# Modulation weights of the first norm as four column groups, with the first gate and up blocks between them

## What was changed

The 1024 by 2048 modulation weights of the first norm are loaded as four groups instead of four steps. A group holds the full depth and 256 columns of the shift and 256 of the scale, so that it makes two chunks of the normalised input ready. The groups have buffers of their own, and the first gate block is loaded between groups 0 and 1, the first up block between groups 1 and 2. The gate block's low part is now made by GpSimd. VectorE turns and adds each group's modulation, then makes the two chunks' rows; TensorE multiplies the chunks 0 to 3 of gate and up between the groups, and chunks 4, 5 and 6, 7 behind them. The identity is loaded first, by SyncE; eight products on zeros stand ahead of the first transposition; the modulation step within a pair stands between gate and up instead of ahead of gate.

```diff
@@ -51,14 +51,13 @@
 W_FF2, W_DN2 = 62, 84
 
 ADA_PRO = 4
-ADA_RING = 2
+GROUP = 256
+WARM = 8
 
 
 def stream_plan():
     plan = []
     ada = lambda c: [("ada", c, 0), ("ada", c, 1)]
-    for c in range(ADA_RING):
-        plan += ada(c)
     for i in range(NPAIR):
         plan += [("w", W_FF1 + 2 * i)] + ada(ADA_PRO + i) + [("w", W_FF1 + 2 * i + 1)]
...
@@ -253,6 +252,7 @@
         alo = place("alo", [P, FC, T], F32R, r)
         sil = place("sil", [P, 2, T], where=r)
         act = place("act", [P, 2, T], where=r)
+        yst_at = r[0]
         yst = place("yst", [P, 2, D], where=r)
         ysts = place("ysts", [TS, D], where=r)
 
@@ -261,7 +261,9 @@
         xtoks = place("xtoks", [TS, D], where=r)
         rows = place("rows", [NROWS, P], where=r)
         crow = place("crow", [CROWS, P], where=r)
-        early = [place(f"early{h}", [P, UNIT], where=r) for h in range(2 * (ADA_PRO - ADA_RING))]
+        group = [place(f"group{g}", [P, 2, KC, GROUP], where=r) for g in range(2)]
+        r = [yst_at]
+        group += [place(f"group{g}", [P, 2, KC, GROUP], where=r) for g in range(2, ADA_PRO)]
 
         r = [region]
...
@@ -503,19 +506,23 @@
                 s = slot_of(key)
                 sp.dma_start(raw[s][:, :].rearrange("p (k n) -> p k n", k=KC), ff_block(w, i)).then_inc(s_raw[s], 16)
 
-            def load_early(c):
-
-                for half in range(2):
-                    e = 2 * (c - ADA_RING) + half
-                    sp.dma_start(early[e][:, :], ada_src(0, 2 * c + half)).then_inc(s_early[e], 16)
-
+            def load_group(g):
+
+                for part in range(2):
+                    c0 = part * D + g * GROUP
+                    sp.dma_start(group[g][:, part, :, :], km(A["w_ada"])[:, :, c0:c0 + GROUP]).then_inc(s_group[g], 16)
+
+            sp.dma_start(const[:, 0:P], A["consts"][:, 0:P]).then_inc(s_ident, 16)
             sp.dma_start(xtok[:, :, :], A["x_prompt"][0].rearrange("(a p) d -> p a d", p=P)).then_inc(s_x, 16)
             sp.dma_start(xtoks[:, :], A["x_sample"][:, 0, :]).then_inc(s_x, 16)
-            for c in range(ADA_RING):
-                for half in range(2):
-                    load_ada(0, c, half, ("ada", c, half))
-            for c in range(ADA_RING, ADA_PRO):
-                load_early(c)
+            load_group(0)
+            load_ff(gate_w[0], 0, ("w", W_FF1))
+            load_group(1)
+            load_ff(up_w[0], 0, ("w", W_FF1 + 1))
+            load_group(2)
+            load_group(3)
+            for half in range(2):
+                load_ada(1, 0, half, ("ada", ADA_PRO, half))
 
             def ff1_step(i, first, sc, q, d):
 
@@ -524,7 +531,6 @@
                 load_ada(sc, q, 1, ("ada", ADA_PRO + first, 1), d)
                 load_ff(up_w[0], i, ("w", W_FF1 + 2 * first + 1), 2 * d)
 
-            ff1_step(0, 0, 1, 0, 0)
             with sp.Fori(0, 2) as o:
                 for q in range(3):
@@ -593,8 +599,21 @@
         @block.gpsimd
         def _(pool):
             late = CW["dist"][0]
-            pool.dma_start(const[:, 0:late], A["consts"][:, 0:late]).then_inc(s_const, 16)
-
+            pool.dma_start(const[:, P:late], A["consts"][:, P:late]).then_inc(s_const, 16)
+
+            def lo(n, t):
+
+                key = ("w", n)
+                s = slot_of(key)
+                pool.wait_ge(s_raw[s], landed(key))
+                pool.wait_ge(s_hi, half_done(n, t))
+                if half_done(n, t) > 1:
+                    pool.wait_ge(s_lo, half_done(n, t) - 1)
+                nc.gpsimd.tensor_tensor(half_view(wlo[n % 2], key, t), half_view(raw[s], key, t), half_view(whi[n % 2], key, t).bitcast(F32),
+                                        ALU.subtract).then_inc(s_lo, 1)
+
+            for t in range(2):
+                lo(W_FF1, t)
             pool.wait_ge(s_sil, 1)
             pool.dma_start(const[:, late:NCONST], A["consts"][:, late:NCONST]).then_inc(s_const_late, 16)
...
@@ -715,13 +725,18 @@
             nc.scalar.activation(misc[:, 4:6], bank[:, 6, 0:2], ACT.Exp).then_inc(s_lamexp, 1)
             for cb in range(4):
                 squares(cb, s_xfirst, cb // 2 + 1)
+            hi(W_FF1, 0)
             row_root(0)
-            norm_hi(0, 0, 1)
-            hi(W_FF1, 0)
             hi(W_FF1, 1)
-            norm_hi(0, 1, KC)
+            norm_hi(0, 0, 4)
             hi(W_FF1 + 1, 0)
-            ff_turn(0, W_FF1, 0, 0, 0)
+            hi(W_FF1 + 1, 1)
+            norm_hi(0, 4, KC)
+            silu(0, W_FF1, 0)
+            hi(W_FF1 + 2, 0)
+            hi(W_FF1 + 2, 1)
+            hi(W_FF1 + 3, 0)
+            act_hi(0, 0)
             with a.Fori(1, NPAIR - 1) as i:
                 ff_turn(i, W_FF1, 0, 1, i - 1)
@@ -961,7 +976,7 @@
                 n = 16 if sc < ADAS - 1 else 8
                 v.wait_ge(s_ada, min(4 * sc + 4, ADAC))
                 dve.transpose(adaT[:, 0:32 * n], bank[:, 4 + sc % 2, 0:32 * n]).then_inc(s_adaT, 1)
-                v.wait_ge(s_adaT, sc + 1)
+                v.wait_ge(s_adaT, sc)
                 b = par[:, R_BADA + 16 * sc:R_BADA + 16 * sc + n].unsqueeze(2).broadcast_to([P, n, 9])
                 dve.tensor_tensor(mod[:, 16 * sc:16 * sc + n, :], adaT[:, 0:32 * n].rearrange("p (t m) -> p t m", t=n)[:, :, 0:9], b, ALU.add).then_inc(s_mod, 1)
@@ -975,7 +990,47 @@
                 v.wait_ge(s_var, t + 1)
                 dve.reciprocal(rstd[:, 0, :], rstd[:, 0, :]).then_inc(s_rstd, 1)
 
-            def norm_rows(t, weights=None):
+            def mod_group(g):
+
+                v.wait_ge(s_ada, g + 1)
+                turned = adaT[:, P * g:P * g + P]
+                ch.link(dve.transpose(turned, bank[:, 4 + 3 * (g % 2), 0:P]))
+                chunks = lambda ap: ap.rearrange("p (s c) m -> p s c m", s=2)[:, :, 2 * g:2 * g + 2, :]
+                b = chunks(par[:, R_BADA:R_BADA + 2 * KC].unsqueeze(2)).broadcast_to([P, 2, 2, 9])
+                ch.link(dve.tensor_tensor(chunks(mod[:, 0:2 * KC, :]), turned.rearrange("p (s t m) -> p s t m", s=2, t=2)[:, :, :, 0:9], b, ALU.add))
+                sc = mod[:, KC + 2 * g:KC + 2 * g + 2, :]
+                gain = par[:, R_N1 + 2 * g:R_N1 + 2 * g + 2].unsqueeze(2).broadcast_to([P, 2, 9])
+                ins = dve.scalar_tensor_tensor(out=sc, in0=sc, scalar=1.0, in1=gain, op0=ALU.add, op1=ALU.mult)
+                if g < ADA_PRO - 1:
+                    ch.link(ins)
+                else:
+                    ins.then_inc(s_mod, 1)
+                    v.wait_ge(s_mod, 1)
+
+            def group_rows(g):
+
+                c0 = 2 * g
+                pair = slice(c0, c0 + 2)
+                ws = work[:, pair, TP:T]
+
+                def scaled(c):
+                    dve.scalar_tensor_tensor(out=work[:, c, 0:TP], in0=x[:, c, 0:TP], scalar=mod[:, KC + c, 0:1], in1=rstd[:, 0, 0:TP],
+                                             op0=ALU.mult, op1=ALU.mult).then_inc(s_h, 1)
+
+                scaled(c0)
+                ch.link(dve.tensor_tensor(ws, x[:, pair, TP:T], rstd[:, 0:1, TP:T].broadcast_to([P, 2, TS]), ALU.mult))
+                ch.link(dve.tensor_tensor(ws, ws, mod[:, KC + c0:KC + c0 + 2, 1:9], ALU.mult))
+                ch.link(dve.tensor_tensor(ws, ws, mod[:, pair, 1:9], ALU.add))
+                ch.link(dve.tensor_copy(hhi[:, pair, TP:T], ws))
+                ch.link(dve.tensor_tensor(hlo[:, pair, TP:T], ws, hhi[:, pair, TP:T].bitcast(F32), ALU.subtract))
+                scaled(c0 + 1)
+                for c in (c0, c0 + 1):
+                    v.wait_ge(s_h, c + 1)
+                    v.wait_ge(s_hhi, c + 1)
+                    dve.scalar_tensor_tensor(out=hlo[:, c, 0:TP], in0=work[:, c, 0:TP], scalar=mod[:, c, 0:1], in1=hhi[:, c, 0:TP].bitcast(F32),
+                                             op0=ALU.add, op1=ALU.subtract).then_inc(s_hlo, 1)
+
+            def norm_rows(t):
 
                 v.wait_ge(s_rstd, t + 1)
...
@@ -1061,13 +1113,23 @@
             ch.link(dve.tensor_scalar(misc[:, 6:7], misc[:, 6:7], -LAM_INIT, None, ALU.add))
 
             ch.link(dve.tensor_scalar(misc[:, 7:8], C("coeflam"), misc[:, 6:7], C("coef1"), ALU.mult, ALU.add))
+            mod_group(0)
             variance(0)
-            mod_add(0)
-            v.wait_ge(s_mod, 1)
-            coefficients(0, R_N1)
-            norm_rows(0, W_FF1)
+            v.wait_ge(s_rstd, 1)
+            group_rows(0)
+            mod_group(1)
+            group_rows(1)
+            v.wait_ge(s_lo, half_done(W_FF1, 1))
             lo(W_FF1 + 1, 0)
-            ff_turn(0, W_FF1, 0, 0, 0, 0)
+            lo(W_FF1 + 1, 1)
+            for g in range(2, ADA_PRO):
+                mod_group(g)
+                group_rows(g)
+            lo(W_FF1 + 2, 0)
+            lo(W_FF1 + 2, 1)
+            lo(W_FF1 + 3, 0)
+            act_mul(0, W_FF1, 0)
+            act_lo(0, 0)
             with v.Fori(1, 4) as i:
                 ff_turn(i, W_FF1, 0, 0, 1, i - 1)
@@ -1471,6 +1530,19 @@
                                      start=(kc == 0), stop=(kc == KC - 1))
```

(82 more changed lines are left out.)

## The program it belongs to

```python
def decoder_layer(x, c, lp, lam_init, attend):
    B, T, _ = x.shape
    mod = (jax.nn.silu(c) @ lp["w_ada"] + lp["b_ada"]).reshape(B, 1, N_MOD, D_MODEL)
    sh1, sc1, g1, sh2, sc2, g2, sh3, sc3, g3 = [mod[:, :, i] for i in range(N_MOD)]
    h = rms_norm(x, lp["norm_ffn1"]) * (1.0 + sc1) + sh1
    x = x + 0.5 * g1 * swiglu(h, lp["ffn1_w_gate"], lp["ffn1_w_up"], lp["ffn1_w_down"])
    h = rms_norm(x, lp["norm_mix"]) * (1.0 + sc2) + sh2
    proj = h @ lp["w_in"]
    ...
    x = x + g2 * mixed
    h = rms_norm(x, lp["norm_ffn2"]) * (1.0 + sc3) + sh3
    x = x + 0.5 * g3 * swiglu(h, lp["ffn2_w_gate"], lp["ffn2_w_up"], lp["ffn2_w_down"])
```

## Where the time went without the edit

| | |
|---|---|
| median of 3 runs | 799.55 us (794.65 to 800.98) |
| span of the profiled execution | 795.6 us |
| PE busy | 734.1 us (92%) |
| DVE busy | 479.9 us (60%) |
| ACT busy | 320.7 us (40%) |
| POOL busy | 116.6 us (15%) |
| moved by DMA | 209.53 MB, mean 263 GB/s |

### One profiled run, no edit

The page is one execution under the profiler, slowest core; times in us unless marked ns, Lnnn a source line. Parts: engine busy times, 40 slices in busy tenths (PEclk is TensorE's granted clock), DMA queues, the critical chain, the costliest instruction groups (busy, mean ns, idle before and its releaser), DMA issues.

```text
span 795.6 us, 17085 instructions
## 1 busy us (share of the span) xinstructions
PE 734.1 (92%) x6610; PEld 651.1 (82%) x6610; DVE 479.9 (60%) x684; ACT 320.7 (40%) x515; POOL 116.6 (15%) x167
## 2 busy tenths in 40 slices
PE   5689999999999898988868999999969999999997
PEld 2369898899999798977855667669969999999997
DVE  1635444545444699989997645677765555464452
ACT  1434334334333453333223534455445344344431
POOL 0000000000000300876873332300000000000000
PEclk9799999999999999999998999999989999999999
DMA  9979998988495893999999999964535565655430
GB/s 353 378 242 343 302 323 288 327 292 268 141 308 181 313 384 116 342 406 401 409 404 330 396 407 336 357 231 155 164 102 159 162 190 176 187 168 195 158 113 28
DMA packets 116520, 209.53 MB, mean 263 GB/s; under 512 B 6714, under 2 KB 100186, under 8 KB 104162
## 3 DMA queue, kind: packets, MB, share of 16 engines
q1 hardware_dynamic: 109024, 172.05, 62.4%
q0 software_dynamic: 7200, 36.44, 11.8%
q10 hardware_dynamic: 226, 0.10, 0.1%
HBM read 205.31 MB, written 3.24 MB: 262 GB/s over the span
## 4 chain that ended last, share of the span: by engine, by line
PE 72%; DVE 11%; DMA 9%; SPq 3%; issue 2%; ACT 2%; ACTq 0%; DVEq 0%
PE bank L1420 19%; PE bank L1421 18%; PE bank L1422 18%; DMA kvA<-in_cache_k_moba 3%; PE bank L1470 3%; DMA early<-in_w_ada 3%; PE bank L1775 3%; PE bank L1664 2%; SPq L434 2%; DMA raw<-in_w_in 2%; PE bank L1735 1%; DVE kvA L1141 1%; DVE kvB L1141 1%; DMA raw<-in_w_ada 1%; PE bank L1736 1%
## 5 line engine op out<-in xcount | busy, mean ns | idle before, releaser
L956 DVE TENSOR_TENSOR wlo<-raw,whi 128x1024 fp32r<-128x1024 f32 (+1 forms) x177 | 208.7, 1200 | 202.3 <-ACT whi L659 199.7
L1420 PE MATMUL bank<-hhi,whi 128*128 128x264 f32 x992 | 290.3, 293 | 17.5 <-DVE hlo L1003 8.4
L1421 PE MATMUL bank<-hlo,whi 128*128 128x264 f32 x992 | 285.2, 288 | 0.0
L1422 PE MATMUL bank<-hhi,wlo 128*128 128x264 f32 x992 | 284.6, 287 | 0.0
L659 ACT ACTIVATE whi<-raw 128x1024 fp32r<-128x1024 f32 (+1 forms) x192 | 194.8, 1034 | 134.5 <-PE bank L1422 80.2
L1420 PEld LDWEIGHTS bank<-hhi,whi 128*128 128x128 f32 x992 | 191.1, 193 | 32.8 <-issue 23.5
L1421 PEld LDWEIGHTS bank<-hlo,whi 128*128 128x128 f32 x992 | 191.4, 193 | 0.2
L1422 PEld LDWEIGHTS bank<-hhi,wlo 128*128 128x128 f32 x992 | 190.1, 192 | 0.0
L1420 PE MATMUL bank<-ahi,whi 128*128 128x264 f32 x416 | 119.7, 288 | 0.4 <-DVE alo L1381 0.4
L1422 PE MATMUL bank<-ahi,wlo 128*128 128x264 f32 x416 | 118.1, 284 | 0.0
L1421 PE MATMUL bank<-alo,whi 128*128 128x264 f32 x416 | 117.8, 283 | 0.0
(11 more groups left out here) (239 smaller groups left out, 793.4 us busy)
## 6 DMA issues: line engine op xcount, KB each, us to landing
raw<-in_w_ada SPq DMA_DIRECT2D x32, 1024.0 KB, 6.9
raw<-in_ffn_w_gate SPq DMA_DIRECT2D x22, 1024.0 KB, 5.4
raw<-in_ffn_w_up SPq DMA_DIRECT2D x22, 1024.0 KB, 5.6
raw<-in_w_in SPq DMA_DIRECT2D x20, 1024.0 KB, 13.3
raw<-in_ffn_w_down SPq DMA_DIRECT2D x16, 1024.0 KB, 5.3
kvB<-in_cache_k_diff POOLq DMA_DIRECT2D x44, 256.0 KB, 6.4
kvA<-in_cache_k_moba SPq DMA_DIRECT2D x44, 256.0 KB, 9.0
kvA<-in_cache_v_moba SPq DMA_DIRECT2D x44, 256.0 KB, 6.5
```

The costliest lines, as they stand in the source:

```text
L956: dve.tensor_tensor(half_view(wlo[key[1] % 2], key, t), half_view(raw[s], key, t), half_view(whi[key[1] % 2], key, t).bitcast(F32), ALU.su ...
L1420: mm(out, wh, xh, start=start, stop=False)
L1421: mm(out, wh, xl, start=False, stop=False)
L1422: return mm(out, wl, xh, start=False, stop=stop)
```

## Forecast, written ahead of the run

Transfers were taken to bound the lead-in and PE's matmuls the rest from about 57 us. Pair 1 ending near 65 against 69.75 us saves close to 5 us; less a little for low clock, this gave 795 us, range 789 to 800.

## Timing with the edit

The edit hardly moved the run time (+0.32%).

The changed kernel takes 800.86 us against 797.75 us for the kernel before (20 runs each): ratio 1.0032, 95% interval 1.0016 to 1.0048, so it is 3 us slower: little, and the runs of the two kernels overlap, but the interval does not reach 1. The profiled executions span 797.9 and 795.6 us.

What follows compares the result with a forecast made beforehand.

Steps and rivals of the forecast that it cites:

- forecast of 5 us less: First two pairs: pair 1 ends near 65 us against 69.75, close to 5 us saved, which the later pairs keep.
- the forecast sum: Last group 38 us, its product 2, matmul runs 6, fifth modulation product 2: pair 0 near 49; 51.5 plus 13.7: near 65.
- The lead-in: Before about 57 us: transfers set the pace; x and constants until about 6 us, then 10.5 MB need 32 us.
- the estimated 320: Loads of groups, gate and up: GB/s assumed for transfers made of 1 KB pieces alone.
- The step that failed: From about 57 us on: close to one stream of matmuls the change does not touch; a pair takes 13.66 us.
- a pair's 4.2 MB fit into 12 us: Later pairs: at 357 GB/s a pair's weights take under 12 us, so the pairs keep the saving.
- The strongest way to the other side: Lead-in: pieces at 290 GB/s, 128-column products at twice the cost; group lands at 42 us, pair 1 near 72, time 802.
- the mixed stretch: Lead-in of the kernel before: full rows mixed with 1 KB blocks moved 357 GB/s, full rows alone 422.

## Looking back

### Why the forecast of 5 us less was wrong

**What was forecast.** The last modulation weights land 9 us later (38 us), but by then half of the first gate and up blocks is multiplied; pair 0 (the first gate and up block) ends near 49, the second gate block starts near 51.5, pair 1 ends near 65 instead of 69.75 us, and the later pairs keep the lead because the bandwidth covers a pair's 4.2 MB. Time 795 us. Measured: 800.86 us against 797.75 us for the kernel before.

**The main cause.** The change also moved the modulation step of every pair from ahead of the gate block to behind it. That brings the next modulation weights, 2 MB, close ahead of the next up block in SyncE's queue, and the up blocks land later: 8.2 us after their issue, as the mean of pairs 3 to 10, in place of 7.2 us. The changed kernel with only the step put back ahead of gate took 797.13 us (ratio to the kernel before 0.999 in place of 1.0032), with no wait of PE between 60 and 196 us. The kernel before with only the step moved between gate and up took 802.67 us (ratio 1.0059), with waits of PE of 4.6 us in that stretch. The changed kernel with the step where the change put it, but the up blocks issued earlier by ScalarE, took 793.41 us (ratio 0.9944), without waits. So the place of the step, together with the place of the up block's issue, turned the gain into a loss. With the up blocks out of the way of the weights the forecast sum holds: pair 1 ends at 64.8 us where 65 was forecast, and the first down product (the first product behind the pairs) comes 4.8 us earlier than before, where close to 5 was forecast.

**The lead-in came out right, in one term by luck.** The last group's product starts at 39.05 us, pair 0 ends at 49.1, the second gate block starts at 50.72. The ten blocks of groups, gate and up ran at 348 GB/s rather than the estimated 320, and landed 3.0 us apart but for one pause of a microsecond; but the first of them landed at 10.98 us, so their stream began at about 8 us and not at 6. The two misses of 2 us each cancel. A group product of 64 matmuls on 128 columns took 1.95 us, the old step of 16 on 512 columns 1.92, so the finer cut cost PE nothing. With the groups read in full 8 KB rows the last product started only 1.3 us earlier, so the pieces cost little.

**The step that failed: pair 1 and all behind it were taken at PE's own pace.** The forecast called everything from 57 us on a stream of matmuls that the change does not touch, although the change moves the modulation step in each of these pairs. It priced that step at its 1.9 us and left its second effect out: the step holds two of the four ring slots, and behind the gate block it frees them 5.9 us later.

In pair 1 the queue's order does the harm. The up block's slot is free from 34.5 us on, but SyncE issues in program order and stands at the modulation weights ahead of it, whose slots come free only at 46 us. So the up block is issued at 47.24 us and lands 10.31 us later, and PE waits 2.01 us for it. Issued by ScalarE at 44.16 us it landed after 5.76 us and PE did not wait.

In the pairs behind, the up blocks form a loop of their own. A block lands; its first half is split, `act` is made, its second half is split, and with this its slot is free and the next up block goes out. From the landing to the next issue this took 6.05 us in the five kernels in which SyncE issues it, and 6.93 us in the pairs in which VectorE also turns the modulation, 6.3 us in the mean. Only for pair 3 of the changed kernel did the weights' wait hold the issue longer, by 1 us. So the loop's period is the time to land plus 6.3 us, and it has to stay under PE's 13.65 us. From the issue of pair 3's up block to that of pair 10's it was 13.36 us per pair in the kernel before and 14.57 us in the changed one. The kernel before had only 0.3 us to spare. These are the up blocks of pairs 3 to 10 in the six profiles:

| kernel | issue to landing, mean (range) | weights issued ahead by, mean | lost by PE from the step of pair 2 to that of pair 10 |
|---|---|---|---|
| before | 7.2 us (5.3 to 8.8) | 4.1 us | 0 |
| changed, step put back ahead of gate | 7.2 us (5.7 to 9.1) | 3.6 us | 0 |
| changed | 8.2 us (6.9 to 9.7) | 2.5 us | 4.9 us |
| before, step moved behind gate | 8.1 us (7.3 to 9.4) | 2.2 us | 3.1 us |
| changed, groups in 8 KB rows | 7.9 us (6.8 to 9.8) | 2.6 us | 4.9 us |
| changed, up blocks issued by ScalarE | 5.5 us (5.2 to 6.3) | another queue | 0 |

The three kernels with the shorter distance to the weights have the longer landings and the waits. That the distance makes the landings is read from this table and from the run with ScalarE's issues; no run moved the weights alone.

Bandwidth was not short: the kernel with ScalarE's issues moved 302 GB/s in the stretch 64 to 186 us and the kernel before 310, the changed kernel 290. That a pair's 4.2 MB fit into 12 us was true and did not decide; the time from issue to landing, plus what must follow before the next issue, did.

The Trainium skill, "DMA: Bandwidth & Descriptors", section "Queues, rings and completion order", says that each DMA engine consumes a queue's descriptors in ring order. The trace agrees: the two halves of the modulation weights and the up block behind them, issued at 76.11, 76.64 and 77.16 us, landed at 81.00, 83.55 and 86.56 us. Its section "Issuing engines are not separate DMA queues" says that a second issuing engine saves only the time that the sequencer takes to initiate a transfer, usually little, since all run on the same 16 DMA engines. An issue took 0.39 us here, but the measured saving was larger, as SyncE's wait for the weights' slots went too: 3.1 us for the up block of pair 1. That the block also landed sooner comes with its place ahead of the weights or with the other queue, and no run here separates the two.

**The ledger**, as the profiles show it: pair 0 ends 3.9 us earlier than before (49.1 against 53.0). In pair 1 the changed kernel loses 3.7 us against PE's pace (17.3 us from step to step in place of 13.65): 2.0 us of waiting for the up block, and the rest a low clock behind that wait. These are windows of the kernel after:

```profile
50.00:60.00 10.00, 7.90 (x64) 6.28 (x64) 2.97 (x4) 1.24 (x2) 0.00 (x0) 1.00 1.07 369
60.00:61.00 1.00, 0.37 (x3) 0.37 (x4) 0.57 (x1) 0.39 (x1) 0.00 (x0) 1.00 0.62 186
61.00:64.60 3.60, 3.60 (x20) 3.60 (x19) 2.85 (x3) 3.59 (x5) 0.00 (x0) 0.53 1.03 431
64.60:68.00 3.40, 3.40 (x30) 3.40 (x30) 1.44 (x2) 0.00 (x0) 0.00 (x0) 1.00 0.99 356
```

After 2 us of idling the granted clock fell to its lower level (1.2 GHz, 0.53 as the mean of the stretch), and a matmul came every 0.22 us in place of 0.12. This part, 1.6 us, does not belong to the change for certain: in the changed kernel with full rows and in the kernel before with the step moved, PE waited 1.8 us at the same place and the clock stayed at 1.00. What decides it is not shown. Pair 1 thus ends at 68.1 us, not at 65: still 1.6 us ahead of the kernel before, whose pair 1 has waits of its own. Pairs 2 to 10 then lose 4.9 us, and the first down product is 3.4 us late. The kernel's median is 3.1 us up.

**The strongest way to the other side was named wrongly.** It was put to slow narrow pieces and costly narrow products. The pieces ran at 348 GB/s, not at 290, and the products took 1.95 us, not twice 1.92.

**Why the step could not simply stay ahead of gate.** With it put back there, pair 1 waits 3.45 us for its modulation weights, which are issued at 46.29 us (47.22 in the kernel before), once the fifth modulation product has freed the slots. All but 0.7 us of the 3.9 us gained in pair 0 are lost there. Of the 8.2 us between the changed kernel and the one with ScalarE's issues, the place of the step alone accounts for 4.1 us at the first down product (195.9 against 191.8 us), and the late loads of pair 1, which both orders of the step suffer from, for the other 4.1 us: pair 1 ends at 69.0 us with the step put back and at 64.8 us with ScalarE's issues. The step behind gate for pair 1 and ahead of it for the pairs behind was not tried.

### What to carry to other kernels

When a consumer of a ring is moved, price what it releases and not only its own time: for each load write down the release that it waits for, what is issued ahead of it in the same queue, and the time from issue to first use. Then follow each slot once around: issue to landing, plus the work up to the release, is a period of its own, to be compared with that of the engine that sets the pace. Here it was 13.4 us against 13.65 before the change and 14.6 us after it. A bandwidth that covers the bytes says nothing about a load that stands behind another one's wait or bytes. Where the chain after a change alternates between issue, landing and split, count back from the stalled product to the issue and ask what kept that issue, even where the releaser named is an arithmetic instruction.

### What was not expected of the hardware

Pieces of 1 KB moved 348 GB/s (10 to 20 us of the kernel after), whole 8 KB rows 422 GB/s (10 to 20 us of the kernel before); from the mixed stretch (357) 320 had been worked out, so a mean of two kinds was a poor guide to one of them. One group's product cost what its columns cost: 64 matmuls of 128 columns took 1.95 us, 16 of 512 columns 1.92 us, though each has its own weight load, a record of 0.11 us that overlaps the products.
